# Attention of the first query tile over its own 128 keys alone, in a fused encoder layer

## Chip, core and metric

One core of a Trainium2 chip runs the kernel, once per call. The metric is device time in microseconds (us) of that core. Engines are named as in the profile: PE is TensorE's matmuls and PEld its weight loads, DVE is VectorE, ACT ScalarE, POOL GpSimd, and SP the queue of SyncE, which issues the loads and stores here.

## What is computed

One layer of a streaming encoder on 640 tokens: 512 of one prompt and eight streams of 16. Three branches (a gated DeltaNet, GDN; sliding-window attention; attention into a memory of 256 tokens) are gated, summed, projected and normalised, and a feed-forward block follows. The change touches the sliding window of the prompt. Its mask goes by chunks of 64 tokens: a query sees its own chunk and the two before it.

```
def sink_attention(q, k, v, valid, sinks):
    s = jnp.einsum('...qkgd,...skd->...kgqs', q, k, preferred_element_type=jnp.float32) * (SWA_HD ** -0.5)
    s = jnp.where(valid, s, -jnp.inf)
    sink = jnp.broadcast_to(sinks.astype(jnp.float32).reshape(SWA_KV_HEADS, SWA_GROUP, 1, 1), s.shape[:-1] + (1,))
    p = jax.nn.softmax(jnp.concatenate([s, sink], axis=-1), axis=-1)[..., :-1]
    return jnp.einsum('...kgqs,...skd->...qkgd', p.astype(v.dtype), v)

def swa_prompt(q, k, v, sinks):
...
    kb, vb = band(k), band(v)
    qb = q.reshape(B, nc, CHUNK, SWA_KV_HEADS, SWA_GROUP, SWA_HD)
    key_chunk = jnp.arange(nc)[:, None] - WIN_CHUNKS + jnp.arange((WIN_CHUNKS + 1) * CHUNK)[None, :] // CHUNK
    valid = (key_chunk >= 0)[:, None, None, None, :]
    o = sink_attention(qb, kb, vb, valid, sinks)
    return o.reshape(B, T, SWA_Q)
```

The first 128 queries have two chunks of their own and none before them, so they see at most the first 128 keys.

## The kernel before

Five engine programs are written out by hand and meet in semaphores; each engine takes its instructions strictly in the order written. The stages follow one another: the input projections; the GDN branch with its scan over five tiles of 128 tokens; the attention stage, from some 336 to 494 us; the mix of the three branches with its gates, partly by Strassen's scheme; the output projection; the feed-forward block.

The attention stage is a pipeline over 32 units (`UNITS`, line 472). A unit is a query tile of 128 rows with two heads or two streams. Units 0 to 3 are window attention of the prompt's tile 0 (`"wp"`, t = 0), units 4 to 7 that of the streams (`"ws"`), then come units against the memory (`"ms"`, `"mp"`) and the later tiles, four window units for each. A window unit of the prompt goes through these steps:

- PE, `scores` (L1106): two matmuls of 128 queries by 256 keys into a PSUM bank pair. A matmul on fp32 data stands in the trace as two records, each with a weight load.
- DVE, `front` (L1728): scale and mask in one step (L1742), the row maximum (L1753), two additions on 128x2 (L1754, L1755).
- ACT, `exponentials` (L2418): one activation for each of the two heads (L2427) and a small one for the sink.
- DVE, `back` (L1757): the sum with the sink, its reciprocal, and the product over the whole tile (L1766).
- PE, `probs_turned` (L1145): four 128x128 transposes, one record each, into one PSUM bank; ACT, `turned` (L2434) copies the bank.
- PE, `values` (L1158): four matmuls, two for each head (L1171); ACT, `outputs` (L2441) copies the result.

For the prompt's tile 0 the keys are taken from `k0 = 0` as for tile 1, all 256, and the mask `win0` (line 125) puts -1e30 on every key from 128 on, so their probabilities are zeros.

In step n of the loop PE runs the scores of unit n, then a gate piece if one is due, then the transposes of unit n - 2 and the values of unit n - 3:

```
for n in range(NU + 3):
    if n < NU:
        scores(n)
    if n in PIECE_STEP:
        piece(PIECE_STEP.index(n))
    if 2 <= n <= NU + 1:
        probs_turned(n - 2)
    if n >= 3:
        values(n - 3)
```

A piece (L1195) is 24 matmuls of the first gate and its branch, whose operands are split into a high and a low part. SP loads its weights (L676), ACT casts the high part (`piece_high`, L2346), POOL subtracts to get the low part (`piece_low`, L2797). `PIECE_STEP` (line 477) puts pieces 0, 1 and 2 into steps 1, 2 and 3, the next ones into steps 5, 6, 7 and 8. Piece 2 needs the GDN output of all five tiles in both parts, and its tail is spread over steps 0 to 2 (`AFTER`, line 156): `og` on DVE (L1701, L1704) makes a tile's gated output, `oh` on ACT (L2403) its high part, `ol` on DVE (L1708) its low part `o_low`. The step number and the tile number differ: step 0 has oh(4), og(2), ol(4), step 1 oh(2), og(3), ol(2), step 2 oh(3), ol(3).

In step n ACT runs piece_high if one is due, the exponentials of unit n, the `oh` of that step, a gate's tanh (L2469, L2470) if one is due, the copy `turned` of unit n - 2, and the copy `outputs` of unit n - 3. DVE runs the front of unit n, the `og` and `ol` of that step, the back of unit n - 1, and the gated sum of a piece (L1774).

Of the kernel before, what the change touches and what calls it, by code (L numbers as in the profile page):

```python
# [15 lines left out]
ALU = mybir.AluOpType  # L16
# [182 lines left out]
def build(nc, xT, memT, w_h, w_ab, w_mem, w_piece, w_mix, w_tiles, conv_w, conv_s, dt_b, a_log, norm_w,  # L199
          sinks, sinks_row, ln1, ln2, s0, ckT, cvT, cv, cmkT, cmv, consts,  # L200
          o_y, o_ps, o_pconv, o_pk, o_pv, o_pm, o_ss, o_sconv, o_skT, o_svT):
    with ExitStack() as ctx:
# [273 lines left out]
        NU = len(UNITS)  # L476
        PIECE_STEP = [1, 2, 3, 5, 6] + [p * (NU + 1) // (PIECES - 1) for p in range(5, PIECES)]
        W_SCALE, M_SCALE = 64 ** -0.5, P ** -0.5

        def factor_raw(name, p):  # L480

# [318 lines left out]
        def _(pe):  # L800
# [156 lines left out]
            def tok(t):  # L957
                return slice(t * P, (t + 1) * P)
# [147 lines left out]
            def scores(n):  # L1106
                kind, t, m = UNITS[n]
                if n < 2:
                    bank_read(2 * n, 2 * n + 1)
                else:  # L1110
                    pe.wait_ge(sem("exp_out"), n - 1)
                b = sc_ps[n % 2]
                if kind == "wp":
                    k0 = max(t - 1, 0) * P
                    for g in range(2):
                        r = slice(64 * g, 64 * g + 64)
                        mm = pe.matmul(b[:, g, :], h3[r, W_Q + m, tok(t)],  # L1117
                                       h3[r, W_K, k0:k0 + 256], start=True, stop=True)
                if kind == "ws":
                    pe.wait_ge(sem("ck_in"), 32)  # L1120
                    pe.wait_ge(sem("qs_out"), 1)
                    for e in range(2):
                        j = 2 * m + e
                        for g in range(2):
                            r = slice(64 * g, 64 * g + 64)
                            q = qs_sb[r, j, :, :].rearrange("p m t -> p (m t)")
                            pe.matmul(b[r, e, 0:P], q, ck_sb[r, j, :], start=True, stop=True)
                            mm = pe.matmul(b[r, e, P:], q, h3[r, W_K, NP:TOK],
                                           start=True, stop=True)
                if kind == "mp":  # L1130
                    pe.wait_ge(sem("mkT_out"), 2)
                    for u in range(2):
                        mm = pe.matmul(b[:, u, :], h3[:, M_Q + 2 * m + u, tok(t)],  # L1133
                                       mkT[:, 2 * m + u, :], start=True, stop=True)
                if kind == "ms":
                    pe.wait_ge(sem("cm_in"), 64 * (m + 1))
                    for e in range(2):
                        for h in range(H):
                            mm = pe.matmul(b[32 * h:32 * h + 32, e, :],
                                           h3[:, M_Q + h, NP + 32 * m:NP + 32 * m + 32],  # L1140
                                           cm[:, e, 0, h * 256:h * 256 + 256], start=True, stop=True,
                                           tile_position=(0, 32 * h))
                mm.then_inc(sem("sc_mm"), 1)

            def probs_turned(n):  # L1145
                pe.wait_ge(sem("prob_out"), n + 1)
                if n == 0:
                    bank_read(4)
                else:
                    pe.wait_ge(sem("pT_out"), n)  # L1150
                b = ps[4]
                for u in range(2):
                    for st in range(2):
                        mm = pe.transpose(b[:, (2 * u + st) * P:(2 * u + st + 1) * P],  # L1154
                                          sm_sb[n % 3][:, u, st * P:(st + 1) * P], ident)
                mm.then_inc(sem("pT_mm"), 1)

            def values(n):  # L1158
                kind, t, m = UNITS[n]
                pe.wait_ge(sem("pT_out"), n + 1)  # L1160
                if n == 0:
                    pe.wait_ge(sem("vtok_out"), 2)
                else:
                    pe.wait_ge(sem("at_out"), n)
                b, pT = ps[5], pT_sb[n % 2]
                if n and UNITS[n - 1][0] == "ms":
                    pe.transpose(b[:, 3 * P:4 * P], ms_rows, ident)
                if kind == "wp":
                    for st in range(2):
                        for u in range(2):  # L1170
                            mm = pe.matmul(b[64 * u:64 * u + 64, 0:P], vtok[max(t - 1, 0) + st][:, 64 * u:64 * u + 64],  # L1171
                                           pT[:, u, st, :], start=st == 0, stop=st == 1)
                for u in range(2):
                    for st in range(2):
                        go = dict(start=st == 0, stop=st == 1)
                        if kind == "mp":
                            c = 512 + (2 * m + u) * P
                            mm = pe.matmul(b[:, u * P:(u + 1) * P], mkv[:, st, c:c + P], pT[:, u, st, :], **go)  # L1178
                    if kind == "ws":
                        for st in range(2):  # L1180
                            for g in range(2):
                                r = slice(64 * g, 64 * g + 64)
                                mm = pe.matmul(b[r, u * 64:u * 64 + 64], vtok[4][:, r] if st else cv_sb[:, 2 * m + u, r],
                                               pT[:, u, st, r], start=st == 0, stop=st == 1)
                    if kind == "ms":
                        for st in range(2):
                            for h in range(H):
                                c = 512 * st + h * P
                                r = slice(32 * h, 32 * h + 32)
                                mm = pe.matmul(b[r, 0:P], pT[:, u, st, r], cm[:, u, 1, c:c + P],  # L1190
                                               start=u == 0 and st == 0, stop=u == 1 and st == 1,
                                               tile_position=(0, 32 * h))
                mm.then_inc(sem("pv_mm"), 1)
# [285 lines left out]
        def _(dve):  # L1479
# [248 lines left out]
            def front(n):  # L1728
# [9 lines left out]
                if n >= 3:  # L1738
                    dve.wait_ge(sem("pT_mm"), n - 2)
                if kind == "wp":  # L1740
                    mask = const("win0" if t == 0 else "win")
                    then_wait(dve.scalar_tensor_tensor(s, b, W_SCALE, mask.unsqueeze(1).to_broadcast([P, 2, 256]),  # L1742
                                                       ALU.mult, ALU.add))
                    sink, nsink = sinkb[:, m::4], nsinkb[:, m::4]
                else:
                    dve.tensor_scalar(s[:, :, 0:P], b[:, :, 0:P], W_SCALE, None, ALU.mult)
                    for e in range(2):
                        x = 112 - ST * (2 * m + e)
                        last = dve.scalar_tensor_tensor(s[:, e, P:], b[:, e, P:], W_SCALE,
                                                        const("snew")[:, x:x + P], ALU.mult, ALU.add)  # L1750
                    then_wait(last)
                    sink, nsink = sinkc.to_broadcast([P, 2]), nsinkc.to_broadcast([P, 2])
# [4 lines left out]
            def back(n):  # L1757

                i = n % 3
                dve.wait_ge(sem("exp_out"), n + 1)  # L1760
                if UNITS[n][0] in ("wp", "ws"):
                    then_wait(dve.tensor_tensor(den[i], den[i], es[i], ALU.add))
                then_wait(dve.reciprocal(rden[i], den[i]))
                if UNITS[n][0] == "ms":
                    then_wait(dve.tensor_tensor(rden[i], rden[i], pair, ALU.mult))
                dve.tensor_tensor(sm_sb[i], sm_sb[i], rden[i].unsqueeze(2).to_broadcast([P, 2, 256]), ALU.mult  # L1766
                                  ).then_inc(sem("prob_out"), 1)

            def first_gated(c):
# [407 lines left out]
        def _(act):  # L2177
# [240 lines left out]
            def exponentials(n):  # L2418
# [5 lines left out]
                    act.wait_ge(sem("pT_mm"), n - 2)  # L2424
                b = sc_ps[n % 2]
                for u in range(2):
                    ins = act.activation(sm_sb[i][:, u, :], sm_sb[i][:, u, :] if window else b[:, u, :], ACT.Exp,  # L2427
                                         bias=nm[i][:, u:u + 1], scale=1.0 if window else M_SCALE,
                                         accum_out=den[i][:, u:u + 1])
                if window:  # L2430
# [3 lines left out]
            def turned(n):  # L2434
                act.wait_ge(sem("pT_mm"), n + 1)
                if n >= 2:
                    act.wait_ge(sem("pv_mm"), n - 1)
                act.copy(pT_sb[n % 2].rearrange("p u s q -> p (u s q)"), ps[4][:, :]
                         ).then_inc(sem("pT_out"), 1)

            def outputs(n):  # L2441
# [468 lines left out]
```

## Time and profile before

| | |
|---|---|
| median of 3 runs | 1156.22 us (1155.82 to 1157.08) |
| profiled execution: its time | 1154.41 us |
| profiled execution: its span, first to last instruction | 1152.6 us |
| mean granted TensorE clock over the span | 0.995 |
| busy: PE, DVE, ACT, POOL | 98%, 59%, 41%, 15% of the span |

The page of the profile gives busy times, the span in slices and the chain of work that ended last. In the timeline each row has a start, a length, the engine, the source line, the operation with its output and inputs, and in brackets how long the engine had been idle before it and which instruction released it. Rows of one kind that follow each other are merged (x8). The granted clock is a share of full speed.

### The profile page before, as it was taken

To read this page: it belongs to the slowest core of one execution; us is meant where nothing else is said; L and a number is where in the kernel's file an instruction comes from. 1 tells how busy PE (TensorE), PEld (TensorE's weight loads), DVE (VectorE), ACT (ScalarE), POOL (GpSimd) and SP (SyncE) were. 2 spreads that over 40 slices of the span, in tenths; PEclk is the share of its full clock that TensorE was granted. 3 is DMA by queue.
4 is the path that set the end of the run, shared out by engine and by line. 5 is a ranking of instruction groups with operands and counts; after the bars stand their busy time and mean duration, and the time that the engine had idled before them with its cause. 6 is when DMAs were issued, how large, how long until landed. Compare 5 with 4: busy or idle time off the path is not lost.

```text
span 1152.6 us, 17875 instructions
## 1 busy us (share of the span) xinstructions
PE 1127.7 (98%) x7145; PEld 1006.2 (87%) x7145; DVE 676.2 (59%) x1048; ACT 470.2 (41%) x887; POOL 168.5 (15%) x115
## 2 busy tenths in 40 slices
PE   9999998999998999999999999999999999999997
PEld 9999986676667888899999988998899899889975
DVE  3765447432276455567887646437695278348647
ACT  4542455314564455644433332232364146315520
POOL 3233214021442112141111002000000000000000
PEclk9999999999999999999999999999999999999999
DMA  7223233007263222240222450123122222322132
GB/s 240 65 74 118 75 102 24 20 1 215 73 204 108 98 85 103 102 147 30 100 92 73 157 160 14 43 79 115 55 74 89 95 75 72 111 73 74 55 129 91
DMA packets 55252, 106.90 MB, mean 93 GB/s; under 512 B 11102, under 2 KB 32134, under 8 KB 54022
## 3 DMA queue, kind: packets, MB, share of 16 engines
q1 hardware_dynamic: 55174, 105.81, 28.5%
q8 instruction: 55, 0.90, 0.3%
q14 instruction: 23, 0.19, 0.1%
HBM read 99.32 MB, written 7.40 MB: 93 GB/s over the span
## 4 chain that ended last, share of the span: by engine, by line
PE 80%; DVE 3%; ACT 1%; issue 1%; DMA 0%; DVEq 0%
PE psum L1305 24%; PE psum L810 15%; PE psum L1424 13%; PE psum L1272 6%; PE psum L1289 4%; PE psum L948 3%; PE psum L927 3%; PE psum L906 2%; PE psum L1154 1%; PE psum L1171 1%; PE psum L930 1%; PE psum L1133 1%; PE psum L1117 1%; PE psum L954 1%; PE psum L1178 1%
## 5 line engine op out<-in xcount | busy, mean ns | idle before, releaser
L1305 PE MATMUL psum<-w_high,hid_low 128*128 128x512 f32 x280 | 108.9, 389 | 0.0
L1305 PE MATMUL psum<-w_high,hid_high 128*128 128x512 f32 x280 | 108.9, 389 | 0.0
L1305 PE MATMUL psum<-w_low,hid_high 128*128 128x512 f32 x280 | 108.9, 389 | 0.0
L1724 DVE TENSOR_TENSOR w_low<-raw,w_high 128x1024 fp32r<-128x1024 f32 (+2 forms) x44 | 56.7, 1289 | 80.3 <-ACT w_high L2415 79.9
L2415 ACT CAST w_high<-raw 128x1024 fp32r<-128x1024 f32 (+2 forms) x44 | 47.1, 1069 | 128.3 <-PE psum L1305 104.9
L810 PE MATMUL psum<-xa_high,wa_high 128*128 128x320 f32 x320 | 74.5, 314 | 0.0
L810 PE MATMUL psum<-xa_low,wa_high 128*128 128x320 f32 x320 | 73.6, 311 | 0.0
L810 PE MATMUL psum<-xa_high,wa_low 128*128 128x320 f32 x320 | 73.5, 311 | 0.0
L1305 PEld LDWEIGHTS psum<-w_high,hid_low 128*128 128x128 f32 x280 | 52.6, 188 | 11.0
L1305 PEld LDWEIGHTS psum<-w_high,hid_high 128*128 128x128 f32 x280 | 52.6, 188 | 10.7
L1305 PEld LDWEIGHTS psum<-w_low,hid_high 128*128 128x128 f32 x280 | 52.6, 188 | 10.7
L2758 POOL TENSOR_TENSOR wa_low<-ring,wa_high 128x1024 fp32r<-128x1024 f32 x18 | 45.0, 2501 | 95.7 <-ACT wa_high L2183 95.7
L2677 ACT CAST w_high<-slots 128x512 fp32r<-128x512 f32 (+1 forms) x36 | 27.2, 764 | 68.0 <-PE psum L1424 37.7
L810 PEld LDWEIGHTS psum<-xa_high,wa_high 128*128 128x128 f32 x320 | 53.6, 190 | 0.7 <-ACT wa_high L2183 0.5
L810 PEld LDWEIGHTS psum<-xa_high,wa_low 128*128 128x128 f32 x320 | 54.1, 190 | 0.0
L810 PEld LDWEIGHTS psum<-xa_low,wa_high 128*128 128x128 f32 x320 | 54.0, 190 | 0.0
L2797 POOL TENSOR_TENSOR piece_low<-ring,piece_high 128x512 fp32r<-128x512 f32 x24 | 33.6, 1399 | 119.8 <-ACT piece_high L2346 119.8
L1531 DVE SCALAR_TENSOR_TENSOR ring<-arena,small,ring 128x664 f32<-128x664 f32 x36 | 44.9, 1248 | 1.3
L1424 PE MATMUL psum<-token_low,w_high 128*128 128x320 f32 x144 | 44.5, 309 | 0.0
L1424 PE MATMUL psum<-token_high,w_low 128*128 128x320 f32 x144 | 44.5, 309 | 0.0
L1424 PE MATMUL psum<-token_high,w_high 128*128 128x320 f32 x144 | 44.5, 309 | 0.0
L810 PE MATMUL psum<-x_high,w_high 128*128 128x320 f32 x176 | 43.0, 311 | 1.4 <-DVE w_low L1724 1.4
(444 smaller groups left out, 3041.7 us busy)
## 6 DMA issues: line engine op xcount, KB each, us to landing
raw<-w_tiles SPq DMA_DIRECT2D x60, 512.0 KB, 3.6
ring<-w_h SPq DMA_DIRECT2D x18, 512.0 KB, 3.6
ring<-w_piece SPq DMA_DIRECT2D x24, 256.0 KB, 2.7
gate_raw<-w_mix SPq DMA_DIRECT2D x12, 512.0 KB, 4.4
pair_raw<-w_tiles SPq DMA_DIRECT2D x12, 512.0 KB, 4.5
work<-cmkT SPq DMA_DIRECT2D x8, 512.0 KB, 4.3
work<-cmv SPq DMA_DIRECT2D x8, 512.0 KB, 5.9
raw<-w_mix SPq DMA_DIRECT2D x13, 256.0 KB, 2.9
```

The lines of the kernel that those rows point to most:

```text
L810: mm = pe.matmul(ps[b0 + half][:, 0:HALF], weights[weight][:, c], act[part][:, k, half * HALF:(half + 1) * HALF], start=start and k == 0 a ...
L927: pe.matmul(ps[6 - f % 2][:, :], w, x3[:, k, 0:NP], start=k == 0, stop=k == KT - 1)
L948: mm = pe.matmul(b[:, h, :], lhsT(h), rhs(h), start=True, stop=True)
L1272: mm = pe.matmul(b, gate_factor[name][weight][:, k], tokens[part][:, k], start=k == 0 and i == 0, stop=k == 3 and i == 2)
L1289: mm = pe.matmul(ps[6 - 2 * j + half][:, 0:HALF], branch_parts[j][weight][:, k], op[1 + br][part][:, k, half * HALF:(half + 1) * HALF], st ...
L1305: mm = pe.matmul(column_quads(ps[bank][:, :]), act[part][:, k, tok(t)], column_quads(weights[weight])[:, :, kk * P:(kk + 1) * P], start=st ...
L1424: mm = pe.matmul(b, factor[name][weight][:, k * P:(k + 1) * P], tokens[part][:, k], start=k == 0 and i == 0, stop=k == 3 and i == 2)
L1531: ins = dve.scalar_tensor_tensor(acc, xw, ww, acc, ALU.mult, ALU.add)
L1724: dve.tensor_tensor(w_low[slot][:, 0:width], raw[slot][:, 0:width], w_high[slot][:, 0:width], ALU.subtract).then_inc(sem("low_out"), 1)
L2415: act.copy(w_high[slot][:, 0:width], raw[slot][:, 0:width]).then_inc(sem("high_out"), 1)
L2758: pool.tensor_tensor(wa[s][1], ring[:, s * 1024:(s + 1) * 1024], wa[s][0], ALU.subtract).then_inc(sem("wa_low"), 1)
L2797: pool.tensor_tensor(piece_parts[n % 2][1], piece_raw[n % 2], piece_parts[n % 2][0], ALU.subtract).then_inc(sem("piece_low"), 1)
```

## The change

A list `KEYS` gives each unit its number of keys: 128 for units 0 to 3, 256 for all others. Every step takes its extent from it. For units 0 to 3 the two score matmuls run over 128 columns, the mask, the maximum and the product on DVE work on 2x128 elements, each exponential on 128, there are two transposes instead of four, ACT copies two of the four blocks of the bank, and the values are two matmuls instead of four. No instruction changes its place, and no semaphore, load or store is added or removed.

```
+        KEYS = [P if u[:2] == ("wp", 0) else 2 * P for u in UNITS]
...
-                        mm = pe.matmul(b[:, g, :], h3[r, W_Q + m, tok(t)],
-                                       h3[r, W_K, k0:k0 + 256], start=True, stop=True)
+                        mm = pe.matmul(b[:, g, 0:KEYS[n]], h3[r, W_Q + m, tok(t)],
+                                       h3[r, W_K, k0:k0 + KEYS[n]], start=True, stop=True)
...
                 for u in range(2):
-                    for st in range(2):
+                    for st in range(KEYS[n] // P):
                         mm = pe.transpose(b[:, (2 * u + st) * P:(2 * u + st + 1) * P],
                                           sm_sb[n % 3][:, u, st * P:(st + 1) * P], ident)
...
                 if kind == "wp":
-                    for st in range(2):
+                    last = KEYS[n] // P - 1
+                    for st in range(last + 1):
                         for u in range(2):
                             mm = pe.matmul(b[64 * u:64 * u + 64, 0:P], vtok[max(t - 1, 0) + st][:, 64 * u:64 * u + 64],
-                                           pT[:, u, st, :], start=st == 0, stop=st == 1)
+                                           pT[:, u, st, :], start=st == 0, stop=st == last)
...
                 if kind == "wp":
-                    mask = const("win0" if t == 0 else "win")
-                    then_wait(dve.scalar_tensor_tensor(s, b, W_SCALE, mask.unsqueeze(1).to_broadcast([P, 2, 256]),
-                                                       ALU.mult, ALU.add))
+                    mask = const("win0" if t == 0 else "win")[:, 0:KEYS[n]]
+                    s = s[:, :, 0:KEYS[n]]
+                    then_wait(dve.scalar_tensor_tensor(s, b[:, :, 0:KEYS[n]], W_SCALE,
+                                                       mask.unsqueeze(1).to_broadcast([P, 2, KEYS[n]]), ALU.mult, ALU.add))
...
-                dve.tensor_tensor(sm_sb[i], sm_sb[i], rden[i].unsqueeze(2).to_broadcast([P, 2, 256]), ALU.mult
+                s = sm_sb[i][:, :, 0:KEYS[n]]
+                dve.tensor_tensor(s, s, rden[i].unsqueeze(2).to_broadcast([P, 2, KEYS[n]]), ALU.mult
                                   ).then_inc(sem("prob_out"), 1)
...
                 for u in range(2):
-                    ins = act.activation(sm_sb[i][:, u, :], sm_sb[i][:, u, :] if window else b[:, u, :], ACT.Exp,
+                    x = sm_sb[i][:, u, 0:KEYS[n]]
+                    ins = act.activation(x, x if window else b[:, u, :], ACT.Exp,
                                          bias=nm[i][:, u:u + 1], scale=1.0 if window else M_SCALE,
                                          accum_out=den[i][:, u:u + 1])
...
-                act.copy(pT_sb[n % 2].rearrange("p u s q -> p (u s q)"), ps[4][:, :]
+                st = KEYS[n] // P
+                act.copy(pT_sb[n % 2][:, :, 0:st], ps[4][:, :].rearrange("p (u s q) -> p u s q", u=2, s=2)[:, :, 0:st]
                          ).then_inc(sem("pT_out"), 1)
```

## Rows read from the trace of the kernel before

**Rows 1.** The page: busy time of the engines; the chain that ended last, by engine.

```profile
PE 1127.7 (98%) x7145; PEld 1006.2 (87%) x7145; DVE 676.2 (59%) x1048; ACT 470.2 (41%) x887; POOL 168.5 (15%) x115
...
PE 80%; DVE 3%; ACT 1%; issue 1%; DMA 0%; DVEq 0%
```

**Rows 2.** PE's waits from 355 us on: us in total, times, longest us.

```profile
PE psum L810 <- DVE w_low L1724: 1.4, 1, 1.4
...
PE psum L1167 <- ACT arena L2461: 0.5, 1, 0.5
```

**Rows 3.** Timeline from 336 to 352 us, where units 0 to 3 begin.

```profile
336.70 1.14 PE L1117 MATMUL psum<-arena 64*128 64x256 f32 x8 [1.36 <-DVE work L1694]
...
337.52 0.69 DVE L1742 SCALAR_TENSOR_TENSOR work<-psum,cst 128x512 f32<-128x512 f32 x1 [0.89 <-PE psum L1117]
...
340.45 0.61 ACT L2403 CAST o_high<-arena 128x512 fp32r<-128x512 f32 x1
...
340.97 0.61 ACT L2346 CAST piece_high<-ring 128x512 fp32r<-128x512 f32 x1
...
341.66 1.27 POOL L2797 TENSOR_TENSOR piece_low<-ring,piece_high 128x512 fp32r<-128x512 f32 x1 [7.70 <-ACT piece_high L2346]
...
343.03 0.53 PE L810 MATMUL psum<-x_high,piece_high 128*128 128x320 f32 x2 [0.84 <-issue]
...
346.06 0.62 ACT L2346 CAST piece_high<-ring 128x512 fp32r<-128x512 f32 x1 [0.83 <-DMA ring<-w_piece]
...
346.76 1.33 POOL L2797 TENSOR_TENSOR piece_low<-ring,piece_high 128x512 fp32r<-128x512 f32 x1 [3.83 <-ACT piece_high L2346]
...
348.51 0.16 DVE L1755 TENSOR_TENSOR small<-small 128x2 f32<-128x2 f32 x1
...
348.71 0.51 ACT L2427 ACTIVATE ring<-ring,small 128x256 f32<-128x256 f32 x1 [2.03 <-DVE small L1755]
...
349.80 0.60 ACT L2403 CAST o_high<-arena 128x512 fp32r<-128x512 f32 x1
...
350.44 0.69 DVE L1708 TENSOR_TENSOR o_low<-arena,o_high 128x512 fp32r<-128x512 f32 x1 [1.76 <-ACT o_high L2403]
...
351.41 0.53 PE L810 MATMUL psum<-o_high,piece_high 128*128 128x320 f32 x2 [3.11 <-DVE o_low L1708]
```

**Rows 4.** DMA issues from 338 to 338.2 us: count, size, us to landing.

```profile
ring<-w_piece SPq DMA_DIRECT2D x1, 256.0 KB, 7.9
```

**Rows 5.** Stretches: us, busy us of PE, PEld, DVE, ACT, POOL, PE clock, DMA, GB/s.

```profile
342.00:343.00 1.00, 0.19 (x2) 0.00 (x1) 0.96 (x2) 0.00 (x0) 0.93 (x1) 1.00 1.00 418
...
353.00:354.00 1.00, 1.00 (x5) 1.00 (x5) 0.90 (x5) 0.13 (x1) 0.41 (x1) 0.50 0.12 49
```

**Rows 6.** Timeline from 356 to 365 us, PE working without a stop.

```profile
356.41 0.50 PEld L1154 LDWEIGHTS psum<-cst,work 128*128 128x128 f32 x4
...
357.08 0.42 PEld L1171 LDWEIGHTS psum<-work,arena 128*64 128x64 f32 x8 [0.17 <-issue]
...
357.19 0.59 ACT L2438 COPY work<-psum 128x512 f32<-128x512 f32 x1 [2.13 <-PE psum L1154]
...
357.67 0.20 PEld L1127 LDWEIGHTS psum<-work,qs_sb 64*64 64x64 f32 x4 [0.17 <-issue]
...
357.79 0.27 ACT L2452 COPY arena<-psum 128x128 f32<-128x128 f32 x1
...
358.85 0.42 DVE L1746 TENSOR_SCALAR work<-psum 128x256 f32<-128x256 f32 x1 [1.21 <-PE psum L1128]
...
360.99 0.30 PEld L810 LDWEIGHTS psum<-x_high,piece_high 128*128 128x128 f32 x2 [0.17 <-issue]
...
363.24 1.29 POOL L2797 TENSOR_TENSOR piece_low<-ring,piece_high 128x512 fp32r<-128x512 f32 x1 [9.82 <-ACT piece_high L2346]
...
363.26 1.28 DVE L1754 TENSOR_TENSOR small<-small 128x2 f32<-128x2 f32 x1
...
364.47 0.51 PEld L1154 LDWEIGHTS psum<-cst,work 128*128 128x128 f32 x4
```

## The prediction

> **What bounds the kernel now.** I read the page first. TensorE (PE) is busy for 98% of the span and holds 80% of the chain that ended last [rows 1]. So an edit is worth what it takes off PE's own stream, or off a stretch in which PE stands still. The list of PE's waits shows where it stands still: after 355 us there is hardly anything, 1.4 us for DVE in the mix and 0.5 us for ACT in the attention [rows 2]. The touched units are 0 to 3, the first four of the attention stage, so I read the timeline of 336 to 352 us, where they begin, with the releaser beside each idle time [rows 3].
>
> The reader is to see a pipeline that is still filling. PE turns from the scores of two units to the first gate piece, then stands idle twice: 0.84 us before piece(1) and 3.11 us before piece(2), which waits for `o_low`, the low part of the last GDN tile [rows 3]. That tile isn't attention at all. But its cast oh(3) on ACT stands behind the exponentials of unit 2 in ACT's fixed order, and these wait 2.03 us for DVE's front of unit 2 (L1755 at 348.51). So attention sets when piece(2) starts, through ACT's queue. From 356 us on PE runs without a stop, and its own passes are the price.
>
> **The change, part by part.** Nothing is reordered, no wait or DMA is added or removed; eight transposes and eight matmuls go, and all other touched instructions work on 256 elements instead of 512.
>
> *Prices.* A PE pass over 128 columns: eight value passes (four matmuls of two passes) take 0.42 us, 0.052 each at L1171 [rows 6]. A score pass over 256 columns I take at twice that, so a unit's four score passes save 0.21 us (by this, eight of them take 0.84 of the 1.14 us of L1117, and the rest is the last one's way through the array) [rows 3]. A transpose: 0.50 us for four, 0.125 each, so two fewer save 0.25 at L1154 [rows 6]. A value step drops four passes, 0.21. On DVE the mask step on 512 elements takes 0.69 at L1742 [rows 3]; a 128x256 operation out of PSUM takes 0.42 at L1746 [rows 6], so 0.27 is saved by each of the mask step, the reduction and the normalising product (the latter two have no row at 256; I price them alike; the ends are 0 and the full 0.69). On ACT a 512-column copy takes 0.59 and a 128-column one 0.27 at L2438 and L2452 [rows 6]: 0.83 ns a column, so each exponential saves 0.11, a unit 0.21 (ends 0 and 0.5, half of its two activations).
>
> *Before piece(2).* Unit 0: scores 0.21, mask 0.27, reduction 0.27, exponentials 0.21, in series 0.96. The cast oh(4) behind them moves from 340.45 to 339.49, the next ACT cast piece_high(1) from 340.97 to 340.01, POOL's piece_low(1) from 341.66 to 340.70, and PE's piece(1) from 343.03 to 342.07 [rows 3]. Unit 1: another 0.54 in DVE's front, less about 0.18, because the two small additions at its end would come at 341.65, while POOL works until 341.97 and holds them (below). That makes 1.32; its exponentials add 0.21, the product of unit 0 0.27, the mask and reduction of unit 2 0.54: the end of unit 2's front moves by 2.34, from 348.51 to 346.17. The exponentials of unit 2 could then start at 346.37 instead of 348.71.
>
> They may not: piece_high(2) stands ahead of them on ACT, and it waited for its weights at 346.06 [rows 3]. That load was issued at 338.10 and landed 7.9 us later, behind a queue of stores issued before it [rows 4], and nothing that the change makes earlier is ahead of it in that queue. So 346.06 stays. The next ACT instruction follows 0.52 us behind such a cast (340.45 to 340.97), at 346.58: the exponentials move by 2.13 and are 0.21 shorter, so oh(3), ol(3) and **piece(2) move by 2.34**, from 351.41 to 349.07. The gate's tanh and its semaphore follow oh(3) and move along. What PE saves earlier (four units' scores, unit 0's transposes, the earlier piece(1)) ends in PE's idle time ahead of piece(2), which stays near 2.9 us. It counts for nothing.
>
> *After piece(2).* PE is the bound, so its passes count in full: transposes of units 1, 2, 3, 3 x 0.25 = 0.75; values of units 0 to 3, 4 x 0.21 = 0.84. **Together 1.6.** No releaser takes over: before, only gaps of 0.17 us stand between these groups [rows 6]; the copies on ACT that the values need lie a whole score step ahead and get shorter too. What DVE and ACT save on these units is hidden under PE.
>
> *The clock.* In the stretch after the 3.11 us stop the granted clock was 0.50 (1.2 GHz); after the shorter stop at 342 it stayed at 1.00 (2.4 GHz) [rows 5]. Piece(2) took 5.00 us (351.41 to 356.41), piece(3) at full clock 3.48 (360.99 to 364.47) [rows 3, 6]: the fall costs 1.5 us. My 2.9 us stop lies nearest to the one with a fall, so I keep the fall and its price in the sum, at zero difference. The Trainium skill ("TensorE: Matmul & The Clock Gate", section "What's actually happening") says that the watch behind this clock runs free and isn't reset by the kernel. By that rule a stop like this one may or may not bring a fall, from run to run; no trace here shows it, and the sum would be 5.4 without the fall.
>
> *Sum.* 2.34 + 1.6 = 3.9 us. From the span of 1152.6 that is 1148.7, from the profiled execution's 1154.41 it is 1150.5. The median of the runs, 1156.22, is 1.8 us above that execution; the same 3.9 gives **1152.3 us**, 0.34% less. Ends: were the shorter DVE steps no faster, the front of unit 2 would move by 0.63 only (scores and two units' exponentials), piece(2) by 0.84, the sum 2.4; were the exponentials no faster, it would move by 1.92, piece(2) too, and the sum would be 3.5. More saving on DVE than priced gains nothing, since the load holds ACT. A measurement of this kernel can tell about 0.2%, 2.3 us, from no change.
>
> **Rivals.**
>
> *The clock does not fall.* The stop is 0.2 us shorter and ends elsewhere. For: one shorter stop left the clock alone. Against: 2.9 is close to 3.1. Gain 3.9 + 1.5 = 5.4, 1150.8 us.
>
> *Unit 2 is caught behind POOL.* At 363.26 a DVE addition of 128x2 took 1.28 us, for just as long as POOL's piece_low beside it (363.24, 1.29) [rows 6]. In my sum unit 2's additions end at about 346.3, and POOL's piece_low(2) starts at 346.76: a margin of under half a microsecond. If DVE is later by that, the additions wait until 348.09, the exponentials start near 348.5, piece(2) moves by 0.4 and the sum is 0.4 + 1.6 = 2.0: 1154.2 us, no change by the 0.2% bound. For: DVE's part rests on prices without rows of their own. Against: two estimates must be off the same way. The Trainium skill ("SBUF — State Buffer", section "SBUF: two separate sides") states this as a rule: the pair of ports that VectorE and GpSimd share is an exclusive lock, and a VectorE operation with two SBUF inputs is one that takes it. The trace agrees with 1.28 against 0.16 us for a like addition by itself (L1755) [rows 3, 6].
>
> *Slower: the same capture in later units.* The shift changes where DVE's small additions fall against POOL's 18 remaining piece_lows. Each capture costs DVE 1.28 - 0.16 = 1.1 us, and PE once DVE's slack is gone. Four such waits on PE would eat the 3.9; six give +2.7, 1158.9 us. For: the phase of the two engines does change over four units. Against: after 372 us the rhythm is PE's and unchanged, and PE waits for DVE nowhere in that stage [rows 2].
>
> **How the numbers follow.** Forecast 0.52, clock without a fall 0.20, caught behind POOL (or piece(2) held back in another way) 0.24, slower 0.04. Faster by over 0.2%: 0.49 of the first, 0.20, and 0.04 of the third, 0.73; slower 0.03; within 0.2%: 0.24. The range takes in the second case with a little run-to-run difference (1150.2) and the third with its spread (1154.8).
>
> **What would show it.** PE should have 7121 matmul records for 7145 (eight transposes and sixteen passes fewer). Right: piece_high(2) still released by its load at about 346; the exponentials of unit 2 straight behind it; piece(2) near 349.1, released by o_low; unit 4's first scores near 354.9 (357.67 before), and the full 3.9 us from the values of unit 3 on. Masks of 0.42 us and exponentials of 0.4 confirm the prices. Wrong: piece(2) at 350.5 or later with a small addition of over 1 us on DVE (POOL rival); piece(2) of 3.5 us (clock rival); idle PE time after 372 us released by DVE (slower). Were the load's landing to move along with the change, my anchor would be wrong, and the gain nearer the DVE chain's.

## The result, and the profile after

The change gains more than forecast. Five runs of the kernel after have a median of 1148.96 us (1148.34 to 1152.12), five of the kernel before in the same comparison 1156.22 (1155.3 to 1157.37): ratio 0.9947 [0.9934, 0.996], so 6.1 us faster (4.6 to 7.6) by the ratio and 7.3 by the medians. A second comparison (below) gives 0.996 [0.9944, 0.9975]. The time forecast was 1152.3 with a range from 1150.2: faster is right, the size is not, and the time lies below the range (e5's, 1150.32, in the second comparison, lies inside it).

The profiled execution of after took 1148.96 us, its span 1147.2; against the profiled execution of before (1154.41, span 1152.6) it is 5.5 us. The page of after, the parts that answer to [rows 1]:

```profile
PE 1121.8 (98%) x7121; PEld 1000.7 (87%) x7121; DVE 673.5 (59%) x1048; ACT 468.4 (41%) x887; POOL 168.7 (15%) x115
...
PE 80%; DVE 3%; ACT 1%; issue 1%; DMA 0%; DVEq 0%
```

PE has the 7121 records that the text had worked out, and still bounds the kernel. PE's waits of after from 336 to 355 us (us in total, times, longest us):

```profile
PE psum L811 <- DVE o_low L1710: 2.4, 1, 2.4
PE psum L1118 <- DVE work L1696: 1.4, 1, 1.4
PE psum L811 <- issue: 0.5, 1, 0.5
```

The stop ahead of piece(2) is 2.4 us now, 3.11 before [rows 3]. The timeline of after, where units 0 to 3 begin (the lines have moved by a few: L1745 is the mask step, L1756 the reduction, L2432 the exponentials, L2407 the cast oh, L1710 its low part, L2350 the cast of a piece's weights; columns as in [rows 3]):

```profile
336.87 0.71 PE L1118 MATMUL psum<-arena 64*128 64x128 f32 x8 [1.36 <-DVE work L1696]
...
337.47 0.42 DVE L1745 SCALAR_TENSOR_TENSOR work<-psum,cst 128x256 f32<-128x256 f32 x1 [0.68 <-PE psum L1118]
337.93 0.42 DVE L1756 TENSOR_REDUCE small<-work 128x2 f32<-128x256 f32 x1
...
339.66 0.60 ACT L2407 CAST o_high<-arena 128x512 fp32r<-128x512 f32 x1
340.17 0.62 ACT L2350 CAST piece_high<-ring 128x512 fp32r<-128x512 f32 x1
...
340.87 1.27 POOL L2803 TENSOR_TENSOR piece_low<-ring,piece_high 128x512 fp32r<-128x512 f32 x1 [6.75 <-ACT piece_high L2350]
...
341.81 0.34 DVE L1757 TENSOR_TENSOR small<-small 128x2 f32<-128x2 f32 x1
...
342.24 0.54 PE L811 MATMUL psum<-x_high,piece_high 128*128 128x320 f32 x2 [0.51 <-issue]
...
344.90 0.43 DVE L1770 TENSOR_TENSOR work<-work,small 128x256 f32<-128x256 f32 x1
...
345.79 0.62 ACT L2350 CAST piece_high<-ring 128x512 fp32r<-128x512 f32 x1 [1.93 <-DMA ring<-w_piece]
...
346.15 0.49 PE L1118 MATMUL psum<-arena 64*128 64x128 f32 x4
346.34 0.16 DVE L1758 TENSOR_TENSOR small<-small 128x2 f32<-128x2 f32 x1
346.49 1.26 POOL L2803 TENSOR_TENSOR piece_low<-ring,piece_high 128x512 fp32r<-128x512 f32 x1 [4.35 <-ACT piece_high L2350]
346.54 0.40 ACT L2432 ACTIVATE ring<-ring,small 128x128 f32<-128x128 f32 x1
...
347.42 0.60 ACT L2407 CAST o_high<-arena 128x512 fp32r<-128x512 f32 x1
...
349.00 0.53 PE L811 MATMUL psum<-o_high,piece_high 128*128 128x320 f32 x2 [2.35 <-DVE o_low L1710]
```

Mask step, reduction and product take 0.42 to 0.43 us and an exponential 0.40, as priced. The cast oh(4), the cast piece_high(1), POOL's piece_low(1) and piece(1) all come 0.96 to 0.97 us earlier once 0.17 is taken off, by which this execution reached scores(0) later (336.87 against 336.70).

The granted clock is where the two profiles part. Stretches of after (columns as in [rows 5]):

```profile
349.00:350.00 1.00, 1.00 (x7) 1.00 (x8) 0.93 (x4) 0.45 (x1) 0.47 (x1) 1.00 0.86 295
...
353.00:354.00 1.00, 1.00 (x17) 0.83 (x19) 0.68 (x2) 0.64 (x2) 0.00 (x0) 1.00 0.35 123
```

In before the stretch from 353 us ran at 0.50, the lower level of 1.2 GHz [rows 5]; in after the clock stays at 1.00, 2.4 GHz, through the stop and behind it. Piece(2) starts at 349.00 and its last pair of records follows at 352.30, at full pace.

Where the 5.5 us came from is read off the starts of four groups in each timeline: the scores of unit 0, piece(2), the prompt's first scores against the memory, and the end of the span. Those memory scores in before, then in after:

```profile
383.17 1.13 PE L1133 MATMUL psum<-work,arena 128*128 128x256 f32 x4
```

```profile
377.68 1.13 PE L1134 MATMUL psum<-work,arena 128*128 128x256 f32 x4
```

The middle two stretches hold all of it: from scores(0) to piece(2) 14.71 us became 12.13 (2.58 less); from piece(2) to the first memory scores 31.76 became 28.68 (3.08 less); from there to the end 769.4 and 769.5. Less the 0.17 of the late start that is 5.5.

### The profile page after: what moved, and what is told of

The parts are those of the page before. It is cut to its first block, busy times and chain, and to the rows that moved or that the text cites. A ratio compares the mean times of both kernels' runs of the same rounds, so it can differ in the third digit from the quotient of the medians.

```text
span 1147.2 us, 17827 instructions
## 1 busy us (share of the span) xinstructions
PE 1121.8 (98%) x7121; PEld 1000.7 (87%) x7121; DVE 673.5 (59%) x1048; ACT 468.4 (41%) x887; POOL 168.7 (15%) x115
## 4 chain that ended last, share of the span: by engine, by line
PE 80%; DVE 3%; ACT 1%; issue 1%; DMA 0%; DVEq 0%
PE psum L1307 24%; PE psum L811 15%; PE psum L1426 13%; PE psum L1274 6%; PE psum L1291 4%; PE psum L949 3%; PE psum L928 3%; PE psum L907 2%; PE psum L1155 1%; PE psum L931 1%; PE psum L1134 1%; PE psum L1118 1%; PE psum L1173 1%; PE psum L955 1%; PE psum L1180 1%
```

## The experiments

All runs in one table. Stop is PE's wait ahead of piece(2); fall says whether the granted clock fell behind it; A is scores(0) to piece(2), B is piece(2) to the prompt's first memory scores, A to end is scores(0) to the end of the span, in the profiled execution. The kernels of one comparison ran on one chip; e1 to e4, e5 to e8 and e9 to e12 are such comparisons, with runs of the kernel before beside them (medians 1155.48, 1156.15, 1156.58).

| run | median us (runs) | ratio to before | stop | fall | A | B | A to end |
|---|---|---|---|---|---|---|---|
| before (first profile) | 1156.22 (5) | | 3.11 | yes | 14.71 | 31.76 | 815.9 |
| after (first profile) | 1148.96 (5) | 0.9947 [0.9934, 0.996] | 2.35 | no | 12.13 | 28.68 | 810.3 |
| e1 before again | 1156.15 (11) | 1.0006 [0.9997, 1.0015] | 3.08 | yes | 14.67 | 31.69 | 815.7 |
| e2 before, stop filled | 1153.5 (11) | 0.9984 [0.9975, 0.9993] | 1.13 | no | 14.67 | 30.21 | 814.0 |
| e3 after, stop filled | 1150.3 (5) | 0.9954 [0.994, 0.9967] | 0.41 | no | 12.14 | 28.67 | 810.1 |
| e4 transposes and values alone | 1154.57 (11) | 0.999 [0.9981, 0.9999] | 3.29 | yes, long | 15.78 | 30.83 | 815.9 |
| e5 after again | 1150.32 (6) | 0.996 [0.9944, 0.9975] | 2.37 | no | 12.15 | 28.68 | 810.1 |
| e6 the front alone | 1150.89 (6) | 0.9961 [0.9945, 0.9976] | 2.24 | no | 12.23 | 30.22 | 811.7 |
| e7 after, load early | 1152.26 (12) | 0.9971 [0.9961, 0.9981] | 2.76 | yes | 13.25 | 30.23 | 812.9 |
| e8 after, oh(3) early | 1149.0 (6) | 0.9939 [0.9924, 0.9954] | 0.62 | no | 10.61 | 28.67 | 808.7 |
| e9 after, stop longer | 1150.87 (6) | 0.996 [0.9945, 0.9976] | 2.97 | yes | 12.75 | 30.22 | 812.2 |
| e10 the same, filled | 1149.98 (6) | 0.995 [0.9935, 0.9964] | 1.03 | no | 12.77 | 28.68 | 810.8 |
| e11 before, oh(3) early | 1152.36 (8) | 0.9962 [0.9949, 0.9975] | none | no | 13.19 | 30.44 | 812.9 |
| e12 before, one run | 1152.53 (1) | | 3.08 | yes | 14.67 | 31.75 | 815.6 |

B reads like a scale: 31.7 (all passes, with a fall), 30.2 (one of the two gone), 28.7 (both gone). Each step is some 1.5 us. Only e4 (a longer fall) and e11 stand beside it.

### The clock behind the stop, in the kernel before

e1 is the kernel before, unchanged. e2 sets idle matmuls ahead of piece(2), in PE's wait, so that PE doesn't stand still for 3.1 us; e3 does the same in the kernel after.

```
 c, part = divmod(n, 3)
+if n == 2:
+    for _ in range(12):
+        pe.matmul(ps[5][:, 0:HALF], xp[0][:, 0, 0:P], xp[0][:, 1, 0:HALF], start=True, stop=True)
 pe.wait_ge(sem("piece_high"), n + 1)
```

> The kernel before, unchanged, to see the granted clock of each of its runs. Theory 1 (the clock): the time of a run goes with its mean clock, about 1.5 us or a little more for each stretch at half clock; the runs of before lie mostly two such stretches below full clock, clock 0.993 to 0.995, spans 1152.6 to 1155.6. Theory 2 (something else, as a DMA landing later in most runs than in the profiled one): the clock is the same 0.995 in fast and slow runs, and the spans differ without it.

> The kernel before with twelve idle matmuls on PE (into a PSUM bank that nothing reads until it is written again) ahead of the waits of piece(2), so that PE works for some 1.8 of the 3.1 us of its stop. They add no output. Theory 1: the clock no longer falls at this stop; piece(2) takes 3.5 us in the trace instead of 5.0, the median goes down by 1.5 to 3.4 us to some 1153 to 1154.7, and the spread of the runs shrinks. Theory 2: nothing moves, 1156, because PE waits for o_low all the same.

> The changed kernel with the same twelve idle matmuls ahead of piece(2); its stop of 2.35 us shrinks to about 0.6. Theory 1: the two runs in five that were at 1150.3 and 1152.1 (clock 0.997 and 0.995) vanish; all runs near 1148.5, median -0.5 us against the changed kernel. Theory 2: the same spread of 1148.3 to 1152.1 as without the matmuls.

The timeline of e2, PE alone, ahead of piece(2):

```profile
347.73 0.70 PE L1117 MATMUL psum<-arena 64*128 64x256 f32 x4
348.36 2.02 PE L1200 MATMUL psum<-x_high 128*128 128x320 f32 x12
```

and its stretch from 353 us:

```profile
353.00:354.00 1.00, 1.00 (x9) 1.00 (x8) 0.93 (x4) 0.00 (x0) 0.54 (x1) 1.00 0.19 78
```

With the idle matmuls the clock stays at 1.00, A is as before and B is 1.5 us shorter. The median is 2.0 us below that of before beside it, 1.8 us by the ratio (0.8 to 2.9). So the fall is worth 1.5 us, as priced, and stands or goes with the stop. The spread of the runs didn't shrink (3.0 us in e2, 3.1 in e1). In after the same fill changes neither A nor B (e3): there is no fall to take away, and the stop itself costs nothing that matmuls in it could save. The expected median near 1148.5 didn't come either (1150.3), so this stop isn't what spreads the runs of after.

e1 bears out its first theory in the main: of the 68 runs of before in these three comparisons, e1's among them, the 13 at a mean clock of 0.994 have a median of 1157.45 us, the 13 at 0.997 one of 1154.45.

### The parts alone

e4 is before with the transposes, their copy and the values cut to 128 keys, all else whole; e6 is after with these three whole again (four transposes, the second pair on the same 128 columns as the first, and eight value matmuls), so it holds the change of scores, DVE and exponentials alone (its value matmuls count the first 128 columns a second time). e5 is after, unchanged.

```
 e4, in probs_turned:
-for st in range(2):
+for st in range(KEYS[n] // P):
...
 e4, in values:
+last = KEYS[n] // P - 1
-    for st in range(2):
+    for st in range(last + 1):
...
```

> The part of the change behind piece(2) alone: units 0 to 3 have two transposes, the copy of two blocks and two value matmuls; scores, mask, maximum, exponentials and product work on 256 keys as before. The sum of the prediction gives 1.6 us for it: median 1154.6. The stop ahead of piece(2) stays at about 3 us, so by theory 1 the clock falls as often as before. If the gain of the change came from anything but its two parts (2.3 us at piece(2), 1.6 us of passes) and the clock, this kernel would gain more than 2 us.

> The changed kernel, unchanged, beside the same runs of before as the kernels of this call. Theory 1 (2.6 us at piece(2), 1.6 us of PE passes, and the 1.5 us that the fall of the clock at the stop cost in before and does not cost here): 5.0 to 6.0 us below before, the higher runs at clocks of 0.995 to 0.997. Theory 2 (the two parts alone, and the first comparison helped by chance): 3.9 us below.

> The part of the change ahead of piece(2) alone: scores, mask, maximum, exponentials and product of units 0 to 3 on 128 keys; four transposes, the full copy and four value matmuls as before, where the second two blocks of each unit are the first two again, so the first tile's output counts its probabilities twice, the second time with the values of the next tile. Theory 1: piece(2) starts within 0.3 us of the changed kernel's, the clock mostly stays up, and the median is 3.5 to 4.3 us below before (2.6 and, in most runs, 1.5). Theory 2: 2.3 us below before, piece(2) taking 5.0 us as before.

The interval of e5 (2.9 to 6.5 us) holds both sums that were set against each other, 3.9 and 5.0 to 6.0; by the medians it is 5.8, and what decides is its profile, 5.6 us shorter from scores(0) to the end than e1's. e6 against e5: A is the same (12.23 and 12.15), B is 1.54 longer. So the front brings piece(2) forward and spares the fall by itself, and the transposes and values bring 1.54 us on top. e4, which has these alone, is less clean: its own gain is 1.2 us by the ratio (0.1 to 2.2) with a stop that still ends in a fall. Its profile shows something else, in a part that it has in common with before. DVE, POOL and PE of e4, 346 to 349 us:

```profile
346.98 1.27 POOL L2800 TENSOR_TENSOR piece_low<-ring,piece_high 128x512 fp32r<-128x512 f32 x1 [3.31 <-ACT piece_high L2348]
347.00 1.80 DVE L1768 TENSOR_TENSOR work<-work,small 128x512 f32<-128x512 f32 x1
...
348.86 0.44 PE L1155 MATMUL psum<-cst,work 128*128 128x128 f32 x2 [1.32 <-DVE work L1768]
```

Unit 0's product took 1.80 us beside POOL's piece_low(2), where the same line takes 0.69 elsewhere; PE's transposes waited 1.32 for it, and A grew by 1.1. The fall is longer as well. Stretches of e4:

```profile
352.00:353.00 1.00, 0.00 (x0) 0.00 (x0) 0.73 (x2) 1.00 (x4) 0.00 (x0) 0.50 0.93 336
...
357.00:358.00 1.00, 1.00 (x6) 1.00 (x5) 0.00 (x0) 0.00 (x0) 0.00 (x0) 0.51 0.09 23
```

The clock was down already inside the stop and stayed down until 358. B lost 0.6 us to that (30.83 for 30.22). In after the product stands at 344.90, 1.2 us ahead of POOL at 346.49, clear of it.

### The load of piece(2)'s weights

e7 is after with the load of piece(2)'s weights issued ahead of the queue of stores, to see whether the load or DVE's front holds the exponentials of unit 2.

```
+sp.wait_ge(sem("piece_high"), 1)
+sp.wait_ge(sem("piece_low"), 1)
+load(piece_raw[0], w_piece[2], "piece0_in")
 for n in range(8):
...
-        load(piece_raw[n % 2], w_piece[n], f"piece{n % 2}_in")
+        if n > 2:
+            load(piece_raw[n % 2], w_piece[n], f"piece{n % 2}_in")
```

> The changed kernel with the weights of piece(2) issued ahead of the eight stores of the stream states, some 7 us earlier, so that they have landed long before ACT comes to them. If the landing of this load bounds the exponentials of unit 2, as the prediction put it, piece(2) starts earlier by some tenths of a microsecond. If the capture of DVE behind POOL bounds it, piece_high(2) runs at about 344 and POOL's piece_low(2) at 344.5 to 345.8, over the additions of unit 0's back and unit 2's front: one of them takes over 1 us, piece(2) starts about 1.3 us later than in the changed kernel, and the median is 1 us or more above it.

DVE, POOL and PE of e7, 344 to 347 us:

```profile
344.63 1.30 POOL L2807 TENSOR_TENSOR piece_low<-ring,piece_high 128x512 fp32r<-128x512 f32 x1 [2.33 <-ACT piece_high L2354]
344.67 1.27 DVE L1769 TENSOR_TENSOR small<-small 128x2 f32<-128x2 f32 x1
...
346.65 0.44 PE L1159 MATMUL psum<-cst,work 128*128 128x128 f32 x2 [0.50 <-DVE work L1774]
```

Its piece(2), and its stretch from 353 us:

```profile
350.27 0.53 PE L815 MATMUL psum<-o_high,piece_high 128*128 128x320 f32 x2 [2.76 <-DVE o_low L1714]
```

```profile
353.00:354.00 1.00, 1.00 (x5) 1.00 (x5) 0.02 (x1) 0.30 (x3) 0.00 (x0) 0.50 0.62 176
```

The earlier load makes the kernel slower: 1.9 us above e5 by the medians (the intervals of the two overlap), 2.8 from scores(0) to the end in the profiles. POOL's piece_low(2) comes 1.9 us earlier than in after and falls on unit 0's additions, one of which takes 1.27 us for 0.15. A is 1.1 longer, the stop 2.76, and the clock falls; the longest stop without a fall is that of e5:

```profile
350.60 0.54 PE L811 MATMUL psum<-o_high,piece_high 128*128 128x320 f32 x2 [2.37 <-DVE o_low L1710]
```

e7 shows the mechanism of the forecast's second rival, brought about on purpose, on unit 0 in place of unit 2, and A pays the 1.1 us that one such capture was priced at.

### A longer stop, and the same stop filled

e6 and after have a stop of 2.2 to 2.4 us and no fall, before and e4 one of 3.1 to 3.3 with a fall; but they differ in other things too. e9 is after with two idle ACT copies ahead of the cast oh(3), which lengthen the stop and touch nothing else on PE; e10 is e9 with the fill of e3.

```
 act.wait_ge(sem("og_out"), n + 1)
+for b in range(2 if t == 3 else 0):
+    act.copy(ps[b][:, 256:512].rearrange("p (h x) -> p h x", h=2), oG[:, 0:2, c])
```

> The changed kernel with two idle copies of 256 columns on ACT ahead of oh(3) (into halves of PSUM banks that nothing reads), so that piece(2) starts some 0.7 us later and the stop is 3.0 to 3.1 us, as long as in the kernel before. Theory 1 (the fall of the clock goes with the length of the stop): piece(2) takes 5.0 us instead of 3.5 in the trace, and the median is 0.7 + 1.5 = 2.2 us above the changed kernel, near 1152.5. Theory 2 (the fall goes with something else in the first 336 us or in the attention of before): 0.7 us above, near 1151.

> The same later piece(2) as in the run before, with the twelve idle matmuls on PE ahead of it, so that the delay is there and the long stop is not. Theory 1: no fall, piece(2) in 3.5 us, 0.7 us above the changed kernel and 1.5 us below the run before. Theory 2: as the run before.

PE of e9 at piece(2), and its stretch from 353 us:

```profile
349.73 0.53 PE L811 MATMUL psum<-o_high,piece_high 128*128 128x320 f32 x2 [2.97 <-DVE o_low L1710]
...
352.34 0.73 PE L811 MATMUL psum<-o_low,piece_high 128*128 128x320 f32 x2
```

```profile
353.00:354.00 1.00, 1.00 (x6) 1.00 (x5) 0.00 (x0) 0.00 (x0) 0.00 (x0) 0.50 0.61 209
```

Idle matmuls, piece(2) and the same stretch of e10:

```profile
346.59 2.02 PE L1202 MATMUL psum<-x_high 128*128 128x320 f32 x12
349.65 0.54 PE L811 MATMUL psum<-o_high,piece_high 128*128 128x320 f32 x2 [1.03 <-DVE o_low L1713]
```

```profile
353.00:354.00 1.00, 1.00 (x11) 0.65 (x12) 0.55 (x2) 0.34 (x1) 0.00 (x0) 1.00 0.57 217
```

0.6 us more of stop brought the fall back, and B is 30.22 for 28.68; with idle matmuls in the same stop, at the same A, it is 28.68 again. That is the plainest pair of the study in its profiles. In the medians it is 0.9 us, less than 1.5, and the two intervals overlap. Nor do the medians show the 2.2 us that e9 was to lose against after: its ratio to before, 0.996, is that of e5, on another chip. The mean clock of each run is on record and speaks for the profiles. The fall in e9's profile (0.63, 0.50, 0.50 and 0.66 in the four stretches from 351 us) takes 0.0015 off the mean over the span; the runs average 0.9962 in e9 and 0.9973 in e10, 0.9956 in e1 and 0.9974 in e2. Falls at other places count in these means too, so whether the fall comes in every run of e9 isn't shown.

### Taking the cast out of attention's queue

oh(3) and ol(3) needn't stand behind unit 2's exponentials. e8 moves them one step ahead in after, and the first gate's tanh ahead of the exponentials; e11 does so in before, with 256 keys.

```
-1: (("oh", 2), ("og", 3), ("ol", 2)), 2: (("oh", 3), ("ol", 3))
+1: (("oh", 2), ("og", 3), ("ol", 2), ("oh", 3), ("ol", 3)), 2: ()
...
+if n == PIECE_STEP[1]:
+    first_gate(0)
 if n < NU:
     exponentials(n)
...
-if n in PIECE_STEP[1::3]:
+if n in PIECE_STEP[4::3]:
```

> The changed kernel with oh(3) and ol(3) moved from step 2 into step 1 and the gate's tanh of piece(1) put ahead of the exponentials of unit 2 on ACT, so that nothing of unit 2 stands ahead of what piece(2) waits for. If the order of ACT's queue is what holds piece(2) back, it starts at about 347.8, when POOL has its piece_low(2) ready, 1.2 us earlier than in the changed kernel; the stop is under 1.2 us, the clock cannot fall there, and the median is 1.2 to 1.8 us below the changed kernel's. If PE's later passes take the time back (unit 0's product comes later by 0.6 us), the gain is under 0.6 us.

> The kernel before, all 256 keys, with only the order of e8: oh(3) and ol(3) in step 1 and the gate's tanh ahead of the exponentials of unit 2. If the order of ACT's queue is the larger lever, piece(2) starts 1 to 2 us earlier than in before and the clock stays up: 2.5 to 3.5 us below before. If unit 0's product, which comes 0.6 us later and meets POOL's piece_low(2), holds PE's transposes instead, as in the profile of e4, the gain is under 1.5 us.

> One more profile of the kernel before. Theory 1: the clock falls again at the stop of over 3 us, piece(2) takes about 5.0 us. In addition it shows whether unit 0's product on DVE takes 0.69 us, as in the first profile, or is caught behind POOL for over 1 us, as in that of e4, which would put piece(2) 1.1 us later.

PE of e8 at piece(2):

```profile
349.05 0.53 PE L811 MATMUL psum<-o_high,piece_high 128*128 128x320 f32 x2 [0.62 <-POOL piece_low L2805]
```

In e8 piece(2) waits for its own weights and no longer for `o_low`; A is 1.5 shorter than in e5, and the time 1149.0, 1.3 us below e5 by the medians (the intervals overlap). By its median it is ahead of both kernels on that chip, 0.9939 [0.9924, 0.9954] of before. e11 is at 0.9962 [0.9949, 0.9975] of before without any cut of the keys, by the ratio as much as e6 with its front, 4.4 us (2.9 to 5.9). Its profile shows less, 2.7 us from scores(0) to the end against e12, where e6's shows 4.0 against e1: 1.5 us in A, and 1.3 in B, since no fall follows. In that profile one of unit 0's additions took 1.22 us beside a POOL subtraction and PE waited 1.9 us ahead of unit 0's transposes, so A could be shorter still. Attention's queue and the stop that it made were worth some 3 us of the kernel before, and the cut of the keys is one way to get them.

## Why the prediction was wrong in size

**The start of piece(2): right, 2.58 for 2.34.** The chain is the one that was followed: the front of unit 2, its exponentials, oh(3), `o_low`. The 0.18 that POOL holds from unit 1 is there (L1757 takes 0.34 us for 0.16), and the last addition of unit 2 starts 0.15 us ahead of POOL's subtraction (346.34 and 346.49). One link differs: the text said that the load of piece(2)'s weights holds ACT at 346.06. It came at 345.79 here, and the exponentials at 346.54 follow at once upon DVE's last addition (346.34 to 346.50), not 0.52 behind the cast. Counted from scores(0), the cast of these weights starts at 9.36 in the first profile of before, but at 9.02 to 9.23 in those of e1, e2 and e12, and at 8.92 and 9.16 in after and e5. The change doesn't move it, as said; the one profile that was read had a late one. Load and DVE end within 0.2 us of each other.

**The passes behind it: right.** 1.6 was forecast; B changes by 1.54 from e5 to e6, where nothing else differs on PE.

**The clock: the step that failed.** The text kept the fall "in the sum, at zero difference", because it put the stop "near 2.9 us". Its own terms give less. It let the scores of all four units eat into the stop; with them, 2.34 less 0.84, 0.25 and 0.96, some 2.8 us are left, near its figure. But three of the four stand ahead of piece(1), which starts upon POOL's piece_low(1) (341.66 and 1.27 us long, piece(1) at 343.03), and drop out. PE's work ahead of the stop ends earlier by the 0.96 of piece(1), the 0.25 of unit 0's transposes, the 0.21 of unit 3's scores and the 0.23 that the transposes no longer wait, 1.65 in all; piece(2) starts 2.34 earlier; so the stop shrinks by 0.69, to 2.4. The measured stop is 2.35. A stop of 2.8 or 2.9 would have been put on the right side, as e7's 2.76 has a fall; 2.4 lies on the other: in the profiles of this study every stop here of 2.76 us and more has a fall behind it (before, e1, e4, e7, e9, e12), and none of 2.37 and less (after, e5, e6 and those that were filled or taken away). e9 against e10, and before against e2, show that the stop does it. That was the first rival, 5.4 us, with a chance of 0.20; the profiles' 5.5 is its sum, and it lies in the intervals of both comparisons (4.6 to 7.6, and 2.9 to 6.5 in the second), the forecast's 3.9 only in the second. The Trainium skill ("TensorE: Matmul & The Clock Gate", section "What's actually happening") says that the watch behind the clock runs free of the kernel. The runs agree in part: e4 and before have nearly the same stop, but by the granted clock from 351 to 352 us (0.58 and 0.97) it fell some 2 us ahead of piece(2) in e4 and 0.5 behind its start in before, and e4's fall is 0.6 us dearer. Whether there was one went with the stop's length in all 14 profiles; an exception in other runs isn't excluded. The row that the text gives for the shorter stop, from 342 us, is that stop itself; the stretches behind it ran at 1.00 too.

**The base.** 7.3 us by the medians of the first comparison is still 1.8 more than the profiles show (the second has 5.8). The forecast took its sum off the median 1156.22, as if what lay between that and the profiled 1154.41 stayed. With the profiles' 5.5 it would have come to 1150.7, inside the range; it is this rest that put the first median below. Part of it may be luck ahead of the change: scores(0) starts at 335.10 in e12, at 336.87 in after and at 338.45 in e5. Two things make that up. The second `xa_low` product of DVE starts at 8.83 us in after:

```profile
8.83 1.56 DVE L1502 TENSOR_TENSOR xa_low<-x_sb,xa_high 128x640 fp32r<-128x640 f32 x2 [3.60 <-ACT xa_high L2199]
```

and at 7.07 in e12 (L1500 there), with PE 1.8 us earlier behind it:

```profile
7.07 1.56 DVE L1500 TENSOR_TENSOR xa_low<-x_sb,xa_high 128x640 fp32r<-128x640 f32 x2 [1.68 <-ACT xa_high L2195]
```

And the clock falls near 88 us in some executions (before, e3, e5, e7, e8, e9, e11), some 1.6 us each time (scores(0) at 336.70 in before and 335.10 in e12, at 338.45 in e5 and 336.87 in after), and not in others (after, e1, e2, e4, e10, e12; e6 has a fall at 12 us); a stretch of e5:

```profile
88.00:89.00 1.00, 1.00 (x5) 1.00 (x4) 0.00 (x0) 1.00 (x1) 1.00 (x1) 0.50 0.00 0
```

e5 had both and took 1150.3 in the median, after had one of them in its profile, and before's e12, with neither, took 1152.53. Counted from scores(0) to the end, all profiles agree: 815.6 to 815.9 for before, 810.1 to 810.3 for after. Another part of the 1.8 may be what only before has, the captured product (1.1) and the longer fall (0.6) that e4's profile shows ahead of where its edit acts or in the stop. Before is close to the first: in e1 unit 0's product starts 0.16 us ahead of POOL's piece_low(2) (346.56 and 346.72), and POOL then takes 1.66 us for 1.27. How often either comes in runs without a profile stays open, and so does the cause of this rest.

**The other rivals.** Unit 2 caught behind POOL didn't happen in the profile: its last addition starts at 346.34 and ends at 346.50, piece_low(2) starts at 346.49, so nothing is left of the 0.46 of margin that was worked out. e7 shows that the mechanism is real, on unit 0 and at 1.1 us. The Trainium skill ("SBUF — State Buffer", section "SBUF: two separate sides") has the pair of ports that VectorE and GpSimd share as an exclusive lock; 1.27 us for an addition of 0.15 and 1.80 for a product of 0.69, each beside a POOL instruction of 1.3, agree with it. The slower case didn't come: from the prompt's first memory scores to the end the two kernels take the same time within 0.1 us.

## What to carry to other kernels

Where PE stands still and the profile shows a lower granted clock behind the stop, work out how long the stop will be afterwards from both of its ends, the work that runs into it and the wait that ends it: shortening it by 0.7 us was worth another 1.5 here. A stop that can't be shortened can be filled with idle matmuls, if they end ahead of the release (e2). And before cutting the work in front of a late instruction, ask whether it needs to stand in that queue at all: moving oh(3), ol(3) and the tanh (e11) brought as much by the ratios as the whole cut of the front (e6), and two thirds of it in the profiles (2.7 and 4.0 us).

## What was not expected of the hardware

The fall is a matter of a few tenths: at this place 2.37 us of stop without, 2.76 with, and its cost comes in one size (some 1.5 us) unless the clock drops well ahead of piece(2) (2.1 in e4). It needs no stop either: in before and e5 PE has no wait between 60 and 92 us, and the clock falls near 88. The times of the same program spread over 6 us (before: 1152.5 to 1158.5), and the profiles name what may make up most of it: 1.8 us at 8 us, 1.6 at 88, and, seen in e4, 1.1 from one captured product and 0.6 from a longer fall. An early load (e7) made the kernel slower, by moving a POOL subtraction onto DVE instructions of 0.15 us.
